# A sum of matrix powers by three applications of one squared matrix

## The diff under test

The sum of powers is now computed by Horner's rule in Q^2: with W1 = (I - Q) U, the result is W1 + Q^2 (W1 + Q^2 (W1 + Q^2 W1)). Only the transpose of Q^2 is needed as the left operand, so the products Q2 and Q4T and their copies on ScalarE go away, and a third application with its sum on VectorE is added. The first product QU moves ahead, and the scheduled positions are set anew. W1 and the running sum Wh have tiles of their own; only the last sum writes W.

```diff
-INV = {"Q": 49.1, "QT": 49.7, "Q2": 52.1, "QU": 52.7, "Q2T": 54.7, "Q2W": 56.9, "Q4T": 57.5, "Q4W": 60.3}
+INV = {"Q": 49.1, "QT": 49.7, "QU": 52.1, "Q2T": 52.7, "H1": 54.7, "H2": 56.9, "H3": 59.1}
...
 TensorE
                 four("QT", xo, v)
-                yield T * n + INV["Q2"]
-                wait_read(pe, ("Q", n))
+                yield T * n + INV["QU"]
                 wait_read(pe, ("QT", n))
-                four("Q2", Q1T, Q1)
-                yield T * n + INV["QU"]
                 pe.wait_ge(uv_ok, 2 * n + 2)
                 four("QU", Q1T, u)
                 yield T * n + INV["Q2T"]
+                wait_read(pe, ("Q", n))
                 four("Q2T", Q1, Q1T)
-                yield T * n + INV["Q2W"]
+                yield T * n + INV["H1"]
                 wait_read(pe, ("QU", n))
                 wait_read(pe, ("Q2T", n))
-                four("Q2W", Q2T, w)
-                yield T * n + INV["Q4T"]
-                wait_read(pe, ("Q2", n))
-                four("Q4T", Q2, Q2T)
-                yield T * n + INV["Q4W"]
-                wait_read(pe, ("Q2W", n))
-                wait_read(pe, ("Q4T", n))
-                four("Q4W", Q4T, w)
+                four("H1", Q2T, W1)
+                yield T * n + INV["H2"]
+                wait_read(pe, ("H1", n))
+                four("H2", Q2T, Wh)
+                yield T * n + INV["H3"]
+                wait_read(pe, ("H2", n))
+                four("H3", Q2T, Wh)
...
 TensorE, scan
                     if j == 0:
-                        wait_read(pe, ("Q4W", n))
+                        wait_read(pe, ("H3", n))
...
 ScalarE
-                for name, tile, at in (("Q", Q1, INV["Q"] + 0.8), ("QT", Q1T, INV["QT"] + 0.8), ("Q2", Q2, INV["Q2"] + 0.8),
-                                       ("Q2T", Q2T, INV["Q2T"] + 0.7), ("Q4T", Q4T, INV["Q4T"] + 0.7)):
+                for name, tile, at in (("Q", Q1, INV["Q"] + 0.8), ("QT", Q1T, INV["QT"] + 0.8), ("Q2T", Q2T, INV["Q2T"] + 0.7)):
...
 VectorE
-                w = W[n % 2][:].rearrange("p t n -> p (t n)")
-                for name in ("QU", "Q2W", "Q4W"):
+                for name, base, dst, op in (("QU", UV[:, 0, :, :], W1, ALU.subtract), ("H1", W1[:], Wh, ALU.add),
+                                            ("H2", W1[:], Wh, ALU.add), ("H3", W1[:], W[n % 2], ALU.add)):
                     yield T * n + INV[name] + 0.7
                     wait_full(dve, (name, n))
-                    if name == "QU":
-                        taken((name, n), dve.tensor_tensor(out=w, in0=UV[:, 0, :, :].rearrange("p t n -> p (t n)").bitcast(F32),
-                                                           in1=bank((name, n))[:, :], op=ALU.subtract))
-                    else:
-                        wait_read(dve, ("QU" if name == "Q2W" else "Q2W", n))
-                        taken((name, n), dve.tensor_tensor(out=w, in0=w.bitcast(F32), in1=bank((name, n))[:, :], op=ALU.add))
+                    if name != "QU":
+                        wait_read(dve, ("QU", n))
+                    taken((name, n), dve.tensor_tensor(out=dst[:].rearrange("p t n -> p (t n)"),
+                                                       in0=base.rearrange("p t n -> p (t n)").bitcast(F32),
+                                                       in1=bank((name, n))[:, :], op=op))
```

More of the change, by code:

```diff
@@ L198, in build_nc @@
     Xoff = sbg("Xoff", [128, 2, 4, 128], F32R)
-    Q1, Q1T, Q2, Q2T, Q4T = (sbg(n, [128, 4, 128], F32R) for n in ("Q1", "Q1T", "Q2", "Q2T", "Q4T"))
+    Q1, Q1T, Q2T = (sbg(n, [128, 4, 128], F32R) for n in ("Q1", "Q1T", "Q2T"))
     xp = {s: sbg("xp" + s, [128, 515], F32R) for s in "kqv"}
@@ L226, in build_nc @@
     UV = sbg("UV", [128, 2, 4, 128], F32R)
+    W1 = sbg("Wu", [128, 4, 128], F32R)
+    Wh = sbg("Wh", [128, 4, 128], F32R)
     W = [sbg(f"W{i}", [128, 4, 128], F32R) for i in range(2)]
@@ L638, in invert @@
             def invert(n):
-                u, v, xo, w = UV[:, 0, :, :], UV[:, 1, :, :], Xoff[:, n % 2, :, :], W[n % 2]
+                u, v, xo = UV[:, 0, :, :], UV[:, 1, :, :], Xoff[:, n % 2, :, :]
                 def four(name, left, right):
```

## The computation

```python
A = jnp.where(strict, jnp.einsum('bhnid,bhnjd->bhnij', k_beta, k) * decay, 0.0)
eye = jnp.eye(CHUNK, dtype=q.dtype)
rhs = jnp.concatenate([v_beta, k_beta * jnp.exp(g)[..., None]], axis=-1)
sol = lax.linalg.triangular_solve(eye + A, rhs, left_side=True, lower=True,
                                  unit_diagonal=True)
...
def step(S, inp):
    qd, w_c, u_c, a_c, ks, gl = inp
    v_new = u_c - jnp.einsum('bhck,bhkv->bhcv', w_c, S)
    o = jnp.einsum('bhck,bhkv->bhcv', qd, S) + jnp.einsum('bhij,bhjv->bhiv', a_c, v_new)
    S = S * jnp.exp(gl)[..., None, None] + jnp.einsum('bhck,bhcv->bhkv', ks, v_new)
    return S, o
```

## The kernel as it stood

| | before |
|---|---|
| time, median of 3 | 1206.95 us (1203.12 to 1215.04) |
| profiled execution: its time, span | 1214.07 us, 1212.5 us |
| TensorE busy | 1012.9 us, 84% |
| TensorE weight loads | 624.6 us, 52% |
| VectorE busy | 588.4 us, 49% |
| ScalarE busy | 573.8 us, 47% |
| GpSimd busy | 579.7 us, 48% |
| TensorE busy in 360 to 460 us | 86.83 of 100 us |
| granted TensorE clock in 360 to 460, 560 to 660, 760 to 860 us | 1.00, 0.91, 0.71 |
| mean of one VectorE sum into W (line 1059), x64 | 684 ns |
| mean of one ScalarE copy of the inverse (line 873, row of s_Q, x64) | 583 ns |

### One profiled run, no edit

One profiled execution on the slowest core, in us unless ns is written; L12 is line 12 of the kernel. 1 busy time (PEld: TensorE's weight loads), 2 busy tenths in 40 slices (PEclk: granted clock), 3 DMA queues, 4 the chain that ended last, 5 costly groups with the idle time before them and its releaser, 6 DMA issues.

```text
span 1212.5 us, 22804 instructions; the slowest of 8 cores (1188.6 to 1212.5 us)
## 1 busy us (share of the span) xinstructions
PE 1012.9 (84%) x5317; PEld 624.6 (52%) x5317; DVE 588.4 (49%) x1510; ACT 573.8 (47%) x1090; POOL 579.7 (48%) x1437
## 2 busy tenths in 40 slices
PE   1386888888888888888888888876859999999997
PEld 1244655555555556556655566565424444444443
DVE  2633455655655655654555555543413444433343
ACT  3644456557567566566566655643212222222222
POOL 1106666666666666666566665660324444440000
PEclk9997899999999999998899989975879999999999
DMA  9403122122122112122112211200682222202443
GB/s 211 143 30 51 33 47 48 35 47 49 34 47 51 42 38 51 42 39 49 33 42 44 44 32 45 43 18 2 136 142 35 36 36 35 36 1 85 159 139 122
DMA packets 74719, 71.22 MB, mean 59 GB/s; under 512 B 39744, under 2 KB 56928, under 8 KB 74592
## 3 DMA queue, kind: packets, MB, share of 16 engines
q1 hardware_dynamic: 54032, 48.75, 14.0%
q0 software_dynamic: 20560, 21.01, 12.0%
HBM read 71.80 MB, written 18.94 MB: 75 GB/s over the span
## 4 chain that ended last, share of the span: by engine, by line
PE 45%; DMA 16%; DVE 15%; issue 12%; ACT 6%; SPq 3%; POOL 1%; DVEq 1%; ACTq 0%; POOLq 0%
PE p_pb L729 16%; PE p_pb L744 9%; DMA s_Grow<-scr_g 7%; PE p_pb L645 5%; PE p_pb L580 4%; PE p_pb L593 3%; DVE s_Xf L1010 3%; DMA s_wbuf<-wsg 3%; PE p_pb L692 2%; DMA s_UVc<-scr_uv 2%; DVE s_junk L987 2%; DVE s_td L1032 2%; DVE s_zt L1072 2%; DMA scr_x<-s_Xf 2%; DVE s_UV L1044 1%
## 5 line engine op out<-in xcount | busy, mean ns | idle before, releaser
L729 PE MATMUL p_pb<-s_hT,s_wbuf 128*128 128x512 bf16 x1024 | 225.8, 384 | 13.0 <-DMA s_wbuf<-wsg 13.0
L580 PE MATMUL p_pb<-s_hT,s_wbuf 128*128 128x512 bf16 x768 | 236.5, 398 | 0.0
L481 POOL TENSOR_TENSOR s_tw<-s_Xb,s_UVb 32x15 f32<-32x15 f32 (+7 forms) x480 | 137.7, 287 | 100.4 <-DMA s_Xb<-scr_x 52.3
L484 POOL TENSOR_TENSOR s_UVb<-s_UVb,s_tw 32x15 f32<-32x15 f32 (+7 forms) x480 | 151.4, 315 | 69.9 <-POOL s_tw L481 1.7
L729 PEld LDWEIGHTS p_pb<-s_hT,s_wbuf 128*128 128x128 bf16 x1024 | 101.2, 99 | 137.7 <-issue 19.9
L882 ACT ACTIVATE s_yv<-p_pb,s_pk 128x128 fp32r<-128x128 f32 x128 | 47.7, 373 | 143.2 <-PE p_pb L692 142.9
L692 PE MATMUL p_pb<-s_zt,s_W 128*128 128x128 f32 x128 | 44.3, 346 | 84.6 <-DVE s_zt L1072 63.5
L525 POOL TENSOR_TENSOR s_acc<-s_Bsb,s_acc 128x512 f32<-128x512 f32 x32 | 40.5, 1265 | 128.9 <-DVE s_xp L1117 128.9
L692 PEld LDWEIGHTS p_pb<-s_zt,s_W 128*128 128x128 f32 x128 | 26.2, 205 | 124.6 <-issue 124.6
L580 PEld LDWEIGHTS p_pb<-s_hT,s_wbuf 128*128 128x128 bf16 x768 | 64.2, 100 | 50.0 <-issue 16.0
L1080 DVE SCALAR_TENSOR_TENSOR s_S<-s_S,s_egl,p_pb 128x128 fp32r<-128x128 f32 x128 | 44.3, 346 | 81.6 <-PE p_pb L697 75.7
(11 more groups left out here) (157 smaller groups left out, 2246.4 us busy)
## 6 DMA issues: line engine op xcount, KB each, us to landing
s_wbuf<-wsg POOLq DMA_DIRECT2D x64, 256.0 KB, 4.4
s_xt<-x SPq DMA_DIRECT2D x16, 512.0 KB, 9.6
s_Grow<-scr_g SPq DMA_DIRECT2D x32, 256.0 KB, 3.3
scr_x<-s_Xf SPq DMA_DIRECT2D x32, 256.0 KB, 2.0
s_xr<-x SPq DMA_DIRECT2D x16, 512.0 KB, 4.2
y<-s_yt SPq DMA_DIRECT2D x16, 512.0 KB, 2.9
s_wo<-wout POOLq DMA_DIRECT2D x4, 1024.0 KB, 24.7
s_Xb<-scr_x SPq DMA_DIRECT2D x128, 8.0 KB
```

Source lines behind the costliest of these rows:

```text
L481: own.up(pool.tensor_tensor(out=tw[:, 0:i, i:16], in0=x[:, 0:i, i:i + 1].to_broadcast([32, i, 16 - i]), in1=u[:, i:i + 1, i:16].to_broadca ...
L484: own.up(pool.tensor_tensor(out=u[:, 0:i, i:16], in0=u[:, 0:i, i:16], in1=tw[:, 0:i, i:16], op=ALU.subtract))
L580: i = pe.matmul(bank(key)[:, :], lhsT=w[:, c, col[s]:col[s] + 128], rhs=hT[:, c, blk(tb)], start=(c == 0), stop=(c == 7))
L729: i = pe.matmul(bank(key)[:, :], lhsT=wbuf[n % 2][:, ch, col:col + 128], rhs=hT[:, ch, blk(tb)], start=(ch == 0), stop=(ch == 7))
```

## Measured

Slower: a run takes 2.5% more time than it did.

The kernel with the change takes 1238.65 us (median; 1236.53 to 1241.19), the kernel before 1207.09 us: ratio 1.0254, 95% interval 1.0197 to 1.031. It is slower by 31.6 us, about 1 us in each of the 32 units.

A forecast was written before the change was run, and what follows sets the result against it. TensorE was taken to set most of the pace, with some waits for VectorE. The terms -32 + 22 + 4 gave -6 us, so 1201 us, range 1186 to 1217.

The forecast's parts named there:

- a saved product: TensorE, each unit: net one group of four tiles less, 0.47 us of its stream, 15 us over 32 units.
- a vanished wait for W: TensorE's wait for VectorE's last W sum should go, as that sum moves earlier: 0.6 us each, 16 to 19 us.
- a VectorE sum on the path: VectorE, between AQ and the last tile's zt: the new sum of H1, 0.68 us, all on the path, +22 us.
- a small wait at the third round: TensorE at H3, the third Horner product: may wait some tenths for the sum of H2, +4 us.
- the two savings of together 32 us: TensorE: one group of four tiles less and no wait for W, together about -32 us.
- The strongest rival in the forecast: H3's three rounds do not fit, 0.7 us more wait per unit at H2 or H3: about 1223 us; slower by over 1%: 0.25.

## Looking back

### Why the prediction was wrong

The forecast was 1201 us, 6 us under the kernel before: a saved product (-15), a vanished wait for W (-16 to -19), a VectorE sum on the path (+22) and a small wait at the third round (+4). The kernel took 1238.65 us against 1207.09 us, 31.6 us more. Below, zt is the VectorE operation whose result the scan's second product on TensorE needs, once for each of a unit's four tiles. A unit at full clock is one of units 2 to 27 of all 8 cores (208 in all) in which TensorE ran at 2.4 GHz throughout.

**The main cause.** The change puts a VectorE sum of 0.68 us (the first of the three Horner sums) just ahead of zt of the scan's last tile, in a stretch where TensorE already waits for VectorE. The same sum added alone to the kernel before, with nothing else changed, took it to 1241.05 us, 1.0289 times its time; moved just behind that zt it cost nothing (1208.69 us, 1.001). In the changed kernel, moving only this sum behind zt brought the time to 1214.31 us, the ratio from 1.0254 down to 1.006: 23 of the 31.6 us.

**The step that failed: the two savings of together 32 us.** With the sum moved out of the way, the forecast's other terms (-32 + 4) give 28 us less than before; measured were 7 us more. A unit at full clock took 22.63 us there against 22.39 us before. By this count the savings account for nearly all of the 37.6 us by which the forecast was off. The next two parts say what became of them.

**The saved product turned into idle time.** TensorE's busy time in a unit did fall as forecast, by 0.45 us (19.22 to 18.77; the forecast had 0.47). Of the two products taken out, the first was put back at its old place. A unit at full clock took 22.98 us with it, exactly as without it; instead, a wait two products later shrank from 20.3 to 6.7 us over 640 us of the slowest core. So there a product more or less only changes a wait. The place that the new order leaves empty is that of the second product taken out, just behind the last zt. No run put work back there; that stretch ends with the wait for the next unit's first zt, and this wait grew (below). The error is in counting a start-to-start time on TensorE as a gain without asking which wait ends behind it.

**The wait for W changed its name and grew.** The last sum did move ahead of the first zt, as foretold. But it now stands on the way to that zt: VectorE makes the last sum as soon as its product is ready, then the output gate (0.66 us from start to start) without a pause, then zt. Before, the gate waited 0.87 us for ScalarE, zt followed, and the last sum came behind both:

```profile
426.02 0.75 DVE L1087 SCALAR_TENSOR_TENSOR s_og<-p_pb,s_gnw,s_zs 128x512 f32<-128x512 f32 x1 [0.87 <-ACT s_o L887]
426.69 0.34 DVE L1072 SCALAR_TENSOR_TENSOR s_zt<-p_pb,s_nec,s_Vs 128x128 fp32r<-128x128 f32 x1
```

TensorE waited 0.6 us for W (16.1 us in 27 waits) and now waits 0.92 us for the first zt. How much of the growth is the later zt, and how much is TensorE's coming earlier by the product it lost, was not separated. When the gate too was moved behind the first zt, the wait shrank to 0.26 us and the next one grew from 0.53 to 1.02 us; the unit at full clock fell to 22.16 us, and the time stayed at 1.0036 (0.9998 to 1.0074), for the clock fell in 56 of 208 units.

**The sum on the path came out right in size, in part by luck, and the clock was missing.** The forecast put 0.68 us a unit, 22 us, on this sum. Added to the kernel before, it lengthened a unit at full clock by 0.64 us (22.39 to 23.03), 20 us in 32 units, but the whole kernel by 34 us. In the changed kernel it is worth 0.35 us of a unit at full clock (22.98 against 22.63), 11 us, and the whole kernel 23 us. What comes on top, 14 and 12 us, is a term that the forecast did not have. The wait, already about 1 us, became 1.5 us, and behind such waits the granted clock of TensorE fell from 1.00 to 0.50, in the row read for some 6.8 us. Only 55 of 208 units kept the full clock, where 191 had. With eight useless tiles of product put into that wait, and VectorE as in the change, 192 units kept it, a unit at full clock was hardly changed (22.91 us), and the ratio was 1.0087: by this the clock's part in the 31.6 us is about 20 us. (Counted by units at full clock alone, 22.98 for 22.39 us, the longer unit would be 19 us and the clock 13; the kernel before has falls of its own, and with work in the wait it has fewer, so the parts can be told to some 7 or 8 us only.)

The trace of before held the warning. Its slowest core fell to 0.91 in the stretch from 560 to 660 us, and there TensorE once waited 2.01 us for a zt, until 568.96 us; stretches of the kernel before (length, busy time of TensorE, of its weight loads, of VectorE, ScalarE and GpSimd, granted clock, DMA share, GB/s):

```profile
568.00:569.00 1.00, 0.04 (x1) 0.07 (x1) 1.00 (x3) 0.59 (x2) 0.81 (x2) 1.00 0.94 99
569.00:570.00 1.00, 1.00 (x5) 0.92 (x6) 0.31 (x1) 0.59 (x2) 0.78 (x2) 0.64 0.92 151
570.00:571.00 1.00, 1.00 (x4) 0.84 (x4) 0.55 (x1) 0.82 (x2) 0.00 (x0) 0.50 0.00 0
```

The clock goes from 1.00 to 0.50 behind the wait here too (the third column from the end). A reader of this trace could have asked what a longer wait does in every unit.

**The strongest rival in the forecast was half right.** It had the three rounds too tight, with 0.7 us of waiting at the second or third, and the wait for W only changing its name. The first half did not happen: TensorE waited for a running sum once in 600 us, for 0.4 us, even with the first sum moved later. The second half did, at the first zt. Its price, 1223 us, still took the saved product as a gain and had no term for the clock.

**What falls, what stays open.** That TensorE's smaller amount of work brought the clock down is refuted by both runs with eight products a unit, the changed kernel with the first product back and the kernel before with one more sum: they are as slow as the change (1.0293 and 1.0289). The new order of the products and the new dealing of the banks can, net of what the change saves, account for no more than the 0.6% left once the sum is moved. Of the waits in units at full clock, the one for the first zt grew most there (0.60 us for W before, 0.93 us for zt); the mean waits for the scan's operands Ks and S (VectorE) and yv (ScalarE) grew by 0.08, 0.16 and 0.09 us. What made these was not separated. Why the clock falls behind some waits of 1.5 us and not behind others was not settled either.

### What to carry to other kernels

Before an operation is priced, find what stands behind it in its engine's order: the same sum cost 2.9% in one place and 0.1%, within the noise, in the next. Work taken from a busy engine is a gain only where that engine's work, and not a wait, ends the stretch; otherwise it turns into idle time. A wait is gone only when nothing else on the way ends as late: moving its cause ahead of another operation can move the wait there. And on TensorE idle time has a second price: when a wait grows, look at the granted clock of the stretches behind it, and price the stretches at half clock as a term of their own.

### What the runs showed of the hardware

A wait of about 1.5 us, in a unit of 23 us in which TensorE is busy for some 82% of the time, can be followed by a stretch at 1.2 GHz, in the row read for 6.8 us. It is not always: in the changed kernel the clock fell within 4 us behind 85 of 205 waits of 1.4 us or more, in the kernel before with the extra sum ahead of zt behind 121 of 213. Behind waits of 0.8 to 1.1 us it fell in 1 of 230 and 1 of 52 cases. In the kernels where the longest wait of most units was about 0.9 us, 182 to 192 of 208 units kept the full clock; where it was 1.5 us, 28 to 55 did. How much TensorE does in a unit didn't decide it: 19.36 us of work with a wait of 1.5 us lost the clock, 18.97 us with a wait of 0.95 us kept it. Work whose result is thrown away, put into the wait, made the changed kernel 1.6% faster (1.0087 / 1.0254 = 0.984).
